# First mixers of a two-block transformer: score and map banks, the triangular inverse in small tiles, decay rows from turned columns

**Profile.** How to read it: one execution, slowest core, us unless ns; L and a number is a source line. 1 busy time by engine, 2 the same in 40 slices (tenths; PEclk the granted TensorE clock), 3 DMA queues, 4 the chain that set the end, 5 groups by cost and what they waited for, 6 DMA issues and landing times.

```text
span 2115.0 us, 33366 instructions
## 1 busy us (share of the span) xinstructions
PE 2084.4 (99%) x12271; PEld 1816.5 (86%) x12282; DVE 1659.2 (78%) x2197; ACT 1195.0 (57%) x1619; POOL 89.0 (4%) x132
## 2 busy tenths in 40 slices
PE   8999999999999999999999999999999999999997
PEld 7888998888888889988888888988888888988886
DVE  6887797888788878878878777877777667877657
ACT  5556566555655565655556546565456455656544
POOL 0000210000000013000000000100000000100000
PEclk9999999999999999999999999999999999999999
DMA  8775432776587644247747765428764545443553
GB/s 321 290 293 186 168 107 80 285 274 255 197 308 278 243 162 135 101 181 299 275 179 295 278 250 216 140 83 321 293 263 162 190 178 218 160 140 140 198 188 149
DMA packets 68341, 448.37 MB, mean 212 GB/s; under 512 B 13600, under 2 KB 16288, under 8 KB 17824
## 3 DMA queue, kind: packets, MB, share of 16 engines
q1 hardware_dynamic: 68256, 447.20, 57.2%
HBM read 444.82 MB, written 2.36 MB: 211 GB/s over the span
## 4 chain that ended last, share of the span: by engine, by line
PE 89%; DVE 5%; ACT 3%; DMA 1%; issue 1%; POOL 0%; SPq 0%; DVEq 0%; ACTq 0%
PE ps L281 28%; PE ps L289 14%; PE ps L426 13%; PE ps L432 7%; PE ps L403 5%; PE ps L310 3%; PE ps L352 1%; PE ps L264 1%; PE ps L270 1%; PE ps L358 1%; PE ps L265 1%; PE ps L353 1%; PE ps L370 1%; PE ps L371 1%; PE ps L375 1%
## 5 line engine op out<-in xcount | busy, mean ns | idle before, releaser
L242 DVE TENSOR_TENSOR w_lo<-raw,w_hi 128x1024 fp32r<-128x1024 f32 x646 | 781.6, 1231 | 233.5 <-ACT w_hi L237 232.8
L237 ACT ACTIVATE w_hi<-raw 128x1024 fp32r<-128x1024 f32 x646 | 667.4, 1050 | 333.6 <-DMA raw<-in_g 128.7
L281 PE MATMUL ps<-hT,w_hi 128*128 128x512 f32 x2688 | 657.0, 391 | 0.3
L281 PEld LDWEIGHTS ps<-hT,w_hi 128*128 128x128 f32 x2688 | 493.1, 188 | 98.1 <-ACT w_hi L237 2.0
L289 PEld LDWEIGHTS ps<-hT,w_lo 128*128 128x128 f32 x2688 | 344.6, 191 | 13.2
L289 PE MATMUL ps<-hT,w_lo 128*128 128x256 f32 x2688 | 348.7, 283 | 0.0
L426 PE MATMUL ps<-w_hi,act_hi 128*128 128x512 f32 x608 | 187.7, 390 | 0.0
L426 PE MATMUL ps<-w_hi,act_lo 128*128 128x512 f32 x608 | 187.3, 389 | 0.0
L2322 DVE SCALAR_TENSOR_TENSOR arena<-arena,cond 128x1024 f32<-128x1024 f32 x144 | 168.5, 1220 | 1.1 <-DMA arena<-in_w_ada 1.1
L432 PE MATMUL ps<-w_lo,act_hi 128*128 128x512 f32 x608 | 162.6, 389 | 0.0
L432 PEld LDWEIGHTS ps<-w_lo,act_hi 128*128 128x128 f32 x608 | 114.1, 188 | 23.8
(11 more groups left out here) (410 smaller groups left out, 2709.5 us busy)
## 6 DMA issues: line engine op xcount, KB each, us to landing
raw<-in_u SPq DMA_DIRECT2D x88, 1024.0 KB, 4.9
raw<-in_d SPq DMA_DIRECT2D x88, 1024.0 KB, 6.9
raw<-in_g SPq DMA_DIRECT2D x87, 1024.0 KB, 4.9
arena<-in_w_ada SPq DMA_DIRECT2D x48, 1536.0 KB, 7.6
raw<-in_w_in SPq DMA_DIRECT2D x54, 1024.0 KB, 4.9
raw<-in_w_out SPq DMA_DIRECT2D x16, 1024.0 KB, 4.9
rows<-in_rows SPq DMA_DIRECT2D x12, 1024.0 KB, 9.0
arena<-in_con SPq DMA_DIRECT2D x1, 1344.0 KB, 11.0
```

The costliest lines, as they stand in the source:

```text
L237: nc.scalar.activation(hi_of(B, j)[:, 0:width], raw[:, slot, half * UNIT:half * UNIT + width], ACT.Copy).then_inc(unit_hi, 1)
L242: nc.vector.tensor_tensor(lo_of(B, j)[:, 0:width], raw[:, slot, half * UNIT:half * UNIT + width], hi_of(B, j)[:, 0:width].bitcast(F32), AL ...
L281: last = nc.tensor.matmul(o, h_[:, k, c], hT[:, :, 4 * half + k, :], start=(half == k == 0), stop=stop and k == 3)
```

**Starting point.**

- median of three runs: 2116.28 us (2116.19 to 2116.59)
- the profiled execution, own time: 2117.29 us
- its span in the trace: 2115.0 us
- TensorE busy: 2084.4 us, 99%
- VectorE busy: 1659.2 us, 78%
- ScalarE busy: 1195.0 us, 57%
- GpSimd busy: 89.0 us, 4%
- chain that ended last: PE 89%, DVE 5%, ACT 3%, DMA 1%, issue 1%
- granted TensorE clock (mean): 0.998
- HBM: 211 GB/s over the span

**Reference program.**

```python
def masked_decay(cum):
    diff = cum[..., :, None] - cum[..., None, :]
    return jnp.exp(jnp.where(causal_tril(), diff, -jnp.inf))

def gated_deltanet(q, k, v, gate, beta_raw, a_raw, ...):
    ...
    gc = jnp.cumsum(heads_to_chunks(g), axis=-1)
    decay = masked_decay(gc)
    kb = kc * bc
    lower = jnp.einsum('nbhcd,nbhmd->nbhcm', kb, kc) * decay * (1.0 - eye)
    t_mat = lax.linalg.triangular_solve(eye + lower, ...)      # inverse of a unit lower triangle
    u = t_mat @ (vc * bc)
    attn = jnp.einsum('nbhcd,nbhmd->nbhcm', qc, kc) * decay
    ...

def diff_attention(q, k, v, ...):          # maps: eight heads of 32
    ...
    scores = jnp.einsum('bhqd,bhkd->bhqk', q_blk, kt)
    p = jax.nn.softmax(jnp.where(allowed, scores, -jnp.inf), axis=-1)
    ...

def mlstm(q, k, v, ...):
    ...
    qk = jnp.einsum('nbhcd,nbhmd->nbhcm', qc, kc)
    ...
```

**Modification.** The inverse takes all eight matrices at once: the step of 16 writes only the 16 columns of each block that change, the steps of 32 are 32x32 matmuls at tile positions, and the turn after the first step is one 32x32-blockwise transpose on VectorE. Maps and scores lie in four banks (2 to 5), one for each head. The scores of the queries move between the halves of projection 7 and wait for VectorE's product of the keys. The rows of the decays are turned from the summed columns (`rows_of(gc, ...)`) between the halves of projection 5, together with the sums of squares. Convolutions b and c go behind later steps on VectorE, and the pieces of the softmax maxima and of two weight splits are put in another order.

```diff
+        def firsts(block):
+            return block.rearrange("p (i n) -> p i n", i=4)[:, :, 0:BASE]
-        def head_scores(name, first, kT, qT):
+        def head_scores(name, kT, qT):
-            low, high, all_ = slice(0, P), slice(P, SEQ), slice(0, SEQ)
-            for h in range(2):
-                part(h, 0, all_, ps[:, first + h, 0:SEQ])
-            for h in range(2):
-                part(h, P, high, ps[:, first + h, SEQ:384]).then_inc(T1.done(f"{name}_{h}"), 1)
-            part(2, 0, all_, ps[:, first + 2, 0:SEQ])
-            after(T1, f"{name}_1")
-            part(3, 0, low, ps[:, first, 384:512])
...
+            for pair in (0, 2):
+                for h in (pair, pair + 1):
+                    part(h, 0, slice(0, SEQ), ps[:, 2 + h, 0:SEQ])
+                for h in (pair, pair + 1):
+                    last = part(h, P, slice(P, SEQ), ps[:, 2 + h, SEQ:384])
+            last.then_inc(T1.done(name), 1)
+        def product_16():
+            for m_ in range(8):
+                c = 2 * P * (m_ % 2)
+                last = nc.tensor.matmul(ps[:, 0, m_ * HALF:(m_ + 1) * HALF].rearrange("p (i n) -> p i n", i=4),
+                                        lT[:, m_ // 2, c:c + P], firsts(x_of(m_, 0)), start=True, stop=True)
+            last.then_inc(inv_p, 1)
+        def update_16():
+            pe.wait_ge(inv_c, 3 * l + 1)
+            for m_ in range(8):
+                last = nc.tensor.matmul(ps[:, 1, m_ * HALF:(m_ + 1) * HALF], x_of(m_, 1), pm[:, m_, 0:HALF], start=True, stop=True)
+            last.then_inc(inv_r, 1)
+        def product_32():
+            pe.wait_ge(inv_x, 3 * l + 1)
+            for m_ in range(8):
+                c = 2 * P * (m_ % 2)
+                for r in (0, 64):
+                    first, second = slice(r, r + 32), slice(r + 32, r + 64)
+                    last = nc.tensor.matmul(ps[second, 2, m_ * 32:(m_ + 1) * 32], lT[first, m_ // 2, c + r + 32:c + r + 64],
+                                            X[first, 0, m_, first], start=True, stop=True, tile_position=(r, r + 32))
+            last.then_inc(inv_p, 1)
+        def update_32():
+            pe.wait_ge(inv_y, l + 1)
+            pe.wait_ge(inv_c, 3 * l + 2)
+            for m_ in range(8):
+                o = slice(m_ * 32, (m_ + 1) * 32)
+                for r in (0, 64):
+                    first, second = slice(r, r + 32), slice(r + 32, r + 64)
+                    last = nc.tensor.matmul(ps[first, 1, o], pm[second, m_, 0:32], X[second, 1, m_, second],
+                                            start=True, stop=True, tile_position=(r + 32, r))
+                    if r == 0:
+                        nc.tensor.matmul(ps[second, 1, o], X[second, 1, m_, second], pm[second, m_, 0:32],
+                                         start=True, stop=True, tile_position=(r + 32, r + 32))
+            last.then_inc(inv_r, 1)
...
+        def maps(c):
+            for j in range(4):
                 part = slice(32 * j, 32 * j + 32)
+                for at, t_, s_ in ((0, 0, slice(0, P)), (P, P, slice(0, SEQ))):
+                    last = nc.tensor.matmul(ps[:, 2 + j, at:at + s_.stop - s_.start], dqk[part, c, t_:t_ + P],
+                                            dqk[part, 2 + c, s_], start=True, stop=True, tile_position=(32 * j, 0))
+            last.then_inc(T1.done(f"map{c}"), 1)
...
-        for h in range(H):
-            prefix_row(3 + h // 2, (h % 2) * SEQ, ld[:, 0, h:h + 1], ld[:, 1, h:h + 1])
-        after(A1, "sq")
...
-        project(5)
+        def turned_g_and_sums():
+            after(A1, "gc")
+            rows_of(gc, "rows_g")
+            after(A1, "sq")
+            for c in range(4):
...
+            last.then_inc(T1.done("sums"), 1)
+        project(5, turned_g_and_sums)
...
-        head_scores("kk", 3, cv[:, 2:4, :], kb)
-        head_scores("qk", 0, cv[:, 2:4, :], cv[:, 0:2, :])
-        project(7)
+        head_scores("kk", cv[:, 2:4, :], kb)
+        def scores_qk():
+            after(V1, "lT")
+            head_scores("qk", cv[:, 2:4, :], cv[:, 0:2, :])
...
-        product(0)
+        product_16()
...
-        project(11, step_0)
-        update(1)
-        product(2)
+        project(11, update_16)
+        product_32()
...
-        update(3)
-        product(4)
+        product_64()
...
-        update(5)
...
+        def updated_16():
+            v.wait_ge(inv_r, 3 * l + 1)
+            x4 = X[:, 0, :, :].rearrange("p m (i n) -> p m i n", i=4)[:, :, :, 0:BASE]
+            nc.vector.tensor_tensor(x4, x4, ps[:, 1, :].rearrange("p (m i n) -> p m i n", m=8, i=4),
+                                    ALU.subtract).then_inc(inv_x, 1)
+            v.wait_ge(inv_x, 3 * l + 1)
+            nc.vector.transpose(X[:, 1, :, :].rearrange("p m n -> p (m n)"),
+                                X[:, 0, :, :].rearrange("p m n -> p (m n)")).then_inc(inv_y, 1)
...
+        after(T1, "rows_g")
         decays(3, 0, dT, gc, ALU.subtract, ALU.min).then_inc(V1.done("dec_g"), 1)
...
-        maxima(0)
+        maxima(0, (0,))
         masked_maps(1)
+        maxima(0, (1,))
         lo(10, (1,))
-        maxima(1)
         after(G1, "dec_m")
         after(T1, "qk_m")
-        score_product(dT2, 3, dT2).then_inc(V1.done("w_m"), 1)
+        score_product(dT2, dT2).then_inc(V1.done("w_m"), 1)
         lo(11, (0,))
+        maxima(1)
```

More of the change, by code:

```diff
@@ L53 @@
 HALF = 64
-LEVELS = 3
-TURNS = 2 * LEVELS - 2
 PAD = 3
@@ L1221, in build @@
     ones_set = sem("ones_set")
-    inv_p, inv_c, inv_r, inv_x, inv_t, inv_y = (sem(f"inv_{c}") for c in "pcrxty")
+    inv_p, inv_c, inv_r, inv_x, inv_y = (sem(f"inv_{c}") for c in "pcrxy")
     blocks_out, blocks_back = sem("blocks_out"), sem("blocks_back")
@@ L1233, in build @@
     SOLVE = " ".join(f"pr{r} ad{r}" for r in range(BASE - 2, 0, -1))
-    T1 = steps("mix1_t", "narrow sums rows_n kk_0 kk_1 kk_2 kk qk_0 qk_1 qk_2 qk rope_t rows_a map00 map01 map02 map03 rows_m map10 map11 "
-                         "map12 map13 qk_m_0 qk_m_1 qk_m_2 qk_m o_m trans_d vt rows_s xt_s o_d cb o_s u1 l21 transA u2 o_g transB "
+    T1 = steps("mix1_t", "narrow cums rows_g sums rows_n kk qk rope_t rows_a map0 rows_m map1 "
+                         "qk_m o_m trans_d vt rows_s xt_s o_d cb o_s u1 l21 transA u2 o_g transB "
                          "transC")
@@ L1241, in build @@
                          "sp_l sp dt ld eb1 beta rs dec_g rn rnx bk ai acol kb qn lT aT cv0 cv1 cv2 conv_v tmp_m mf "
-                         "md m0 m1 mt negm mask_d0 dec_m max_d0 nmax_d0 mask_d1 max_d1 nmax_d1 w_m lam0 lam1 "
-                         "denm rden o_m rec_d lam2 coef add_d cx1 cx2 conv_x cb1 cb2 conv_b cc1 cc2 conv_c vb "
+                         "md m0 m1 mt negm mask_d0 dec_m mask_d1 max_d0 nmax_d0 w_m max_d1 nmax_d1 lam0 lam1 "
+                         "denm rden o_m rec_d lam2 coef add_d cx1 cx2 conv_x vb cb1 cb2 conv_b cc1 cc2 conv_c "
                          "gl o_d sums_d mean_d w_s skip rstd_d norm_d gain_d o_s r2 pre_gate sums_sm pair0 pair1 mean_sm "
@@ L1259, in x_of @@
         return X[:, transposed, i, :]
-    def half_x(g, z):
-        return X[:, z, 4 * g:4 * g + 4, :].rearrange("p m n -> p (m n)")
+    def firsts(block):
+        return block.rearrange("p (i n) -> p i n", i=4)[:, :, 0:BASE]
     def blocks(buf):
@@ L1368, in product @@
[L1368 to L1374, removed]
-                c = 2 * P * (m_ % 2)
[L1376 to L1381, removed]
-            last.then_inc(inv_p, 1)
[L1383 to L1410, removed]
+            for pair in (0, 2):
[3 more added lines that the diff above has]
+                    last = part(h, P, slice(P, SEQ), ps[:, 2 + h, SEQ:384])
@@ new lines, in product_64, with update_64 @@
+        def product_64():
+            pe.wait_ge(inv_x, 3 * l + 2)
+            for m_ in range(8):
+                c = 2 * P * (m_ % 2)
+                last = nc.tensor.matmul(ps[HALF:P, 0, m_ * HALF:(m_ + 1) * HALF], lT[0:HALF, m_ // 2, c + HALF:c + P],
+                                        X[0:HALF, 0, m_, 0:HALF], start=True, stop=True, tile_position=(0, HALF))
+            last.then_inc(inv_p, 1)
+        def update_64():
+            pe.wait_ge(inv_c, 3 * l + 3)
+            for m_ in range(8):
+                last = nc.tensor.matmul(ps[0:HALF, 1, m_ * HALF:(m_ + 1) * HALF], pm[HALF:P, m_, 0:HALF],
+                                        X[HALF:P, 1, m_, HALF:P], start=True, stop=True, tile_position=(HALF, 0))
@@ L1427, in rows_of @@
             last.then_inc(T1.done(name), 1)
-        def maps(c, which):
-            for j in which:
+        def maps(c):
+            for j in range(4):
                 part = slice(32 * j, 32 * j + 32)
[L1434 to L1443, removed]
+                for at, t_, s_ in ((0, 0, slice(0, P)), (P, P, slice(0, SEQ))):
+                    last = nc.tensor.matmul(ps[:, 2 + j, at:at + s_.stop - s_.start], dqk[part, c, t_:t_ + P],
```

(129 more changed lines are left out.)

**After the run.** Change in run time: +0.44%.

The changed kernel takes 2125.89 us (median of five runs, 2124.57 to 2129.25) against 2116.59 us for the kernel before (2116.19 to 2118.26): a ratio of 1.0044, 95% interval 1.0034 to 1.0055. It is 9.3 us slower.

The account below looks back on a forecast made before the run. TensorE was taken to bound the kernel. Savings of 1.5 + 1.6 + 0.8 + 0.3 = 4.2 us a layer, 8.4 for two, less 0.4 for new stops, gave 2108.3 us, range 2103.5 to 2112.5.

Parts of the forecast that it names:

- TensorE sets the time, so work taken out shortens the span nearly in full.: Where the change acts, TensorE is busy 2084.4 of 2115.0 us; VectorE's savings count only through its stream.
- 0.4 us for new stops.: Deduction from the 8.4 us for two layers: decays start half a projection later, query scores wait for VectorE's key product.
- old wait for the mask: First mixers' scores waiting on VectorE, longest 1.3 us for two waits; earlier mask saves about 0.3 us a layer, half its wait.
- decay rows: Four rows from prefix sums, 2.7 us in layer 0, become eight turned columns, about 1.2; saves 1.5 us a layer.
- scores (three sets) and maps (two): Maps go from 18 instructions to 16, two score sets from 36 to 32; with mLSTM scores, saves 0.8 us a layer.
- inverse: Per layer 13.5 us before, 11.4 to 12.4 after; a saving of 1.1 to 2.1 us, taken as 1.6.
- the groups around one update: Inverse before: eight groups of full matmuls at 1.06 us, four 64x64 at 0.61, four of turns at 0.66; 13.5 us.
- forty 32x32 matmuls: In the inverse after the change, each at no more than a 64x64 one's 0.15 us; 5 to 6 us a layer.
- The strongest way to the other side: Two 3 us TensorE stops a layer, or 32x32 matmuls costing 5 us more a layer: 2128 us; chance of slower 0.04.
- full-weight steps of 16: In the inverse after the change, the two steps of 16 keep sixteen full-weight matmuls, 4.0 us a layer.

**Why the prediction was wrong.**

The forecast was 2108.3 us, 8 us faster; it came out 9.3 us slower, at 2125.89 us.

**The main cause.** TensorE stands still for 3.8 and 4.7 us at the first product of the inverse, because the 16x16 blocks solved on GpSimd come back too late, and at each stop the granted clock falls to 0.50 for about 13.6 us, which costs 6.0 and 5.7 us of work on top: 20.3 us in all. The blocks come late because the second half of weight split 7 was moved behind VectorE's key product. That frees the weight slot of load 11 later, SyncE issues load 11 and then the export of the 16x16 blocks directly behind it, and the export takes 6.2 us to land instead of 3.8. TensorE also comes there 2.8 us earlier than before. Moved alone into the old kernel, the half split gave 2125.78 us against 2116.22. With the export issued ahead of load 11 and nothing else altered, the changed kernel took 2106.18 us. With useless matmuls in the stop, which leave the blocks as late but keep the clock at 1.00, it took 2113.98 us.

**"TensorE sets the time, so work taken out shortens the span nearly in full."** This is the step that failed. It was read from waits: TensorE waited for almost nothing on this stretch. But a wait of zero says nothing about how near the next one is. The chain from the key product through the export, GpSimd's solve and the import of the solved blocks ended about 2.5 us before TensorE needed it in layer 0 and 2.1 in layer 1 (estimates from the trace of the kernel before). The spared work alone uses that up: with the half split back in its old place TensorE was ready 3.8 us earlier than before in layer 0, the stops were still 2.5 and 3.3 us, and the kernel took 2119.7 us. The forecast priced neither the chain's slack, nor the moved split, which looked like a matter of VectorE only, nor the slow clock behind a stop.

**"0.4 us for new stops."** Even the small new stops came to more: in the two layers 2.3 us for VectorE's normalised queries ahead of the scores, 2.8 for late weight splits and 1.1 for the operands of a later product, 6.2 us. The old wait for the mask, 1.3 us, is gone altogether, where the forecast had kept half of it. And the missed stop cost 20.3 us, wait and clock together.

**The saving was underestimated.** Forecast, new stops taken off: 8.0 us. The two traces give 12.5 us once the late blocks' stops and the clock are taken out, and the changed kernel with useless matmuls in the stop (fillers) 12.3 (spans of 2115.0 less 2111.4, plus twice the 4.33 us of the fillers). Read from start to start in layer 0, at full clock (the kernel before, and the changed kernel with fillers), the terms are these:

| a layer | forecast before, after | measured before, after | saved |
|---|---|---|---|
| decay rows | 2.7, 1.2 us | 2.7, 0.9 us | 1.8 us |
| scores (three sets) and maps (two) | a saving of 0.8 us | 9.8, 6.3 us | 3.5 us |
| inverse | 13.5, 11.9 us | 11.4, 7.0 us | 4.4 us |

Of these 9.7 us, 2.4 go again to the new short waits, less the old one, and about 1 to the projections, which are cut at more places; the layer is 6.0 us shorter. Two terms were mis-sized. The first is the maps, which were sized by their number of instructions: one set took 1.96 us for 18 and now takes 0.89 for 16 (265.43 to 266.32 in the changed kernel).

```profile
265.43 0.96 PE L1433 MATMUL ps<-arena 32*128 32x128 f32 x16
266.32 0.39 PE L350 MATMUL ps<-w_hi,hT 128*128 128x256 f32 x1
```

The change gave them another place in the banks and dropped their waits for earlier pieces; no run separates the two. The second is the inverse, on both sides. For the kernel before, the forecast multiplied the groups around one update, which are among the dearest: 1.06 us for four full matmuls and 0.66 for four turns. The other groups of full matmuls cost 0.81 to 0.90, as the first product does (0.89 us from start to start), and all turns together take 2.0 us where the forecast had 2.6.

```profile
285.48 1.06 PE L1380 MATMUL ps<-arena 128*128 128x128 f32 x8
286.37 0.33 PE L1109 MATMUL ps<-arena 128*128 128x65 f32 x2
```

For the kernel after, it gave forty 32x32 matmuls 5 to 6 us. In the changed kernel's timeline (TensorE, layer 0) the product of 32, sixteen matmuls, runs from 304.29 to 305.05, and the update of 32, twenty-four, from 309.37 to 310.00:

```profile
304.29 0.69 PE L1378 MATMUL ps<-arena 32*32 32x32 f32 x32
305.05 0.33 PE L1588 MATMUL ps<-base,arena 128*128 128x128 f32 x1
...
309.37 0.21 PE L1389 MATMUL ps<-arena,hidden 32*32 32x32 f32 x1
309.38 0.21 PE L1392 MATMUL ps<-hidden,arena 32*32 32x32 f32 x1
...
310.00 0.66 PE L1417 MATMUL ps<-base,arena 128*128 128x128 f32 x4
```

That is 1.4 us for all forty, 0.035 us for each matmul where I took up to 0.15. The Trainium skill, in "TensorE: Matmul & The Clock Gate", section "Part 3: Packing small matmuls — row/col tiling", says that tiles of the array at different positions can hold weights of their own and run at the same time. The trace agrees with that: at several positions the 48 instructions of the update start 0.013 us apart on average, while eight 64x64 ones at a single position took 0.61 us in the kernel before, 0.076 each. But they are also smaller, and no run here varied the positions alone.

**The decay rows.** Forecast: 2.7 us become 1.2. The eight turned columns run from 233.92 to 234.79, 0.9 us; right, and a little better. The full-weight steps of 16 were near as well: I gave them 4.0 us, and they take 1.83 and 1.71 us (at full clock, in the kernel with the export moved ahead).

**The strongest way to the other side** was named as stops of 3 us at two places a layer, for later decays and for the query scores, with 32x32 matmuls as dear as full ones. Its parts, 12 and some 10 us on top of 2108.3, add up to about 2130 us, not to the 2128 that it gave. That the kernel came near this time is no support for it: there was one stop a layer, at the import of the solved blocks, which the forecast did not look at, the clock behind it was left out, and the small matmuls were cheap.

**What to carry to other kernels.**

Before taking work out of the engine that sets the time, look up every chain it will meet further on and read its slack, not its wait: here 2.5 us of slack were gone, by work taken out and by a reordering that looked free. In a queue that issues DMAs in order, a small transfer on a long chain belongs ahead of a bulk load whose slot is freed by an unrelated instruction; one line moved in SyncE's program was worth 19.7 us (2125.89 to 2106.18). And a stop of TensorE has to be priced with the clock after it, which here cost more than the stop itself.

**What the runs showed of the hardware that I had not expected.**

The length of a stop does not alone decide what it costs in clock. The granted clock was at 0.50 for 13.6 us after stops of 3.3, 3.8 and 4.7 us, for 10.2 us after one of 2.9, for 6.8 us after stops of 2.5 and 1.0, and not at all after stops of 2.1, 1.1 and 0.4 us. A stop of 1.0 us cost 3.4 us of speed, one of 2.1 us none. After the stop of 2.5 us the clock fell 2.6 us after TensorE had begun to work again, after that of 1.0 us 2.2 us after. What else decides, no run here shows.

The time of one kernel also varies more where such stops exist: 2113.84 to 2122.54 us over ten runs with the half split put back, against 2115.55 to 2117.01 over 22 runs of the kernel before. The mean granted clock of each execution goes with it. With the half split put back the fastest had 0.995 and the slowest 0.992, with the half split moved in the old kernel 0.998 (2121.25 us) and 0.993 (2129.58), while all 22 runs of the kernel before had 0.998 or 0.999. In the kernel with fillers eight executions of ten had 0.998 or 0.999, and the two slowest, 2117.83 and 2119.43 us, had 0.996. So the clock falls for longer in some executions than in others of the same kernel.

The same 256 KB exports took 2.8, 3.8, 4.0 or 6.2 us to land in layer 0, by how closely they followed a 1 MB load: with none right ahead, and 1.9, 1.7 and 0.4 us behind one. In layer 1 they took 2.9 us with none right ahead and 6.2 us at 0.4 us behind one; in between the order is not so neat, 4.7 us at 1.9 and 4.2 at 1.7.
